# A decoder layer: the order of splits, loads and the output projection, and added matmuls in TensorE's gaps

**Profile.** The page is one execution under the profiler, slowest core; times in us unless marked ns, Lnnn a source line. Parts: engine busy times, 40 slices in busy tenths (PEclk is TensorE's granted clock), DMA queues, the critical chain, the costliest instruction groups (busy, mean ns, idle before and its releaser), DMA issues.

```text
span 1316.6 us, 16323 instructions
## 1 busy us (share of the span) xinstructions
PE 1225.2 (93%) x6536; PEld 579.1 (44%) x6536; DVE 375.5 (29%) x921; ACT 202.3 (15%) x334; POOL 39.0 (3%) x62
## 2 busy tenths in 40 slices
PE   7999999989879999999999898989899898989996
PEld 6994456676543343343333233333323233333332
DVE  3646542471353122121121302122020202112123
ACT  4442320121130110100101010110101011010101
POOL 2201000000010000000000000000000000000001
PEclk8999999999889999999999999999999999999998
DMA  9985687387939999999999999999999999999994
GB/s 327 251 271 183 200 252 275 128 328 292 408 136 407 426 427 427 427 428 430 427 427 428 428 426 431 427 427 429 427 425 431 427 427 429 427 425 430 425 426 171
DMA packets 62628, 485.08 MB, mean 368 GB/s; under 512 B 6176, under 2 KB 6516, under 8 KB 34336
## 3 DMA queue, kind: packets, MB, share of 16 engines
q1 hardware_dynamic: 58720, 469.46, 87.7%
q0 software_dynamic: 3872, 15.12, 3.6%
HBM read 479.40 MB, written 5.17 MB: 368 GB/s over the span
## 4 chain that ended last, share of the span: by engine, by line
PE 62%; DMA 31%; DVE 4%; ACT 1%; SPq 1%; issue 1%; DVEq 0%; ACTq 0%
PE ps L2003 27%; DMA ring<-in_w_gate_up_dram 15%; DMA late<-in_w_gate_up_dram 13%; PE ps L1611 10%; PE ps L2061 6%; PE ps L1644 5%; PE ps L2043 5%; DMA ring<-in_cache_mem_v_dram 1%; PE ps L1975 1%; PE ps L1778 1%; PE ps L2069 1%; DMA ring<-in_w_out_dram 1%; DMA ring<-in_w_in_dram 1%; PE ps L1796 1%; DVE arena L1224 1%
## 5 line engine op out<-in xcount | busy, mean ns | idle before, releaser
L2003 PE MATMUL ps<-ring,arena 128*64 128x512 f32 x1536 | 360.0, 600 | 13.8 <-DMA ring<-in_w_gate_up_dram 13.8
L1513 DVE TENSOR_TENSOR arena<-arena,ps 128x264 f32<-128x264 f32 x128 | 55.1, 431 | 574.3 <-PE ps L2061 574.3
L2003 PEld LDWEIGHTS ps<-ring,arena 128*64 128x64 f32 x1536 | 98.8, 136 | 199.2 <-issue 160.6
L2043 PE MATMUL ps<-ring,arena 128*64 128x512 f32 x768 | 171.3, 595 | 12.4 <-DMA ring<-in_w_down_dram 12.4
L2043 PEld LDWEIGHTS ps<-ring,arena 128*64 128x64 f32 x768 | 53.7, 137 | 116.3 <-issue 104.0
L957 ACT ACTIVATE arena<-arena 128x512 f32<-128x512 f32 x32 | 20.2, 632 | 470.6 <-DVE arena L1496 470.6
L2061 PE MATMUL ps<-arena 128*128 128x264 f32 x256 | 91.2, 438 | 0.0
L1611 PE MATMUL ps<-arena,ring 128*128 128x256 f32 x384 | 88.8, 386 | 2.2 <-DMA ring<-in_w_out_dram 0.8
L2003 PE MATMUL ps<-late,arena 128*64 128x512 f32 x384 | 90.0, 596 | 0.0
L2061 PEld LDWEIGHTS ps<-arena 128*128 128x128 f32 x256 | 38.1, 188 | 103.9 <-issue 103.9
L1644 PE MATMUL ps<-x_split,w_split 128*128 128x264 f32 x384 | 73.9, 293 | 7.4 <-DVE arena L1001 5.2
(11 more groups left out here) (301 smaller groups left out, 980.4 us busy)
## 6 DMA issues: line engine op xcount, KB each, us to landing
ring<-in_w_gate_up_dram SPq DMA_DIRECT2D x96, 2048.0 KB, 33.8
ring<-in_w_down_dram SPq DMA_DIRECT2D x48, 2048.0 KB, 34.4
late<-in_w_gate_up_dram SPq DMA_DIRECT2D x16, 2048.0 KB, 33.8
arena<-in_w_gate_up_dram SPq DMA_DIRECT2D x16, 1024.0 KB, 31.7
late<-in_w_gate_up_dram SPq DMA_DIRECT2D x16, 1024.0 KB, 34.2
late<-in_w_down_dram SPq DMA_DIRECT2D x8, 2048.0 KB, 35.3
ring<-in_w_in_dram SPq DMA_DIRECT2D x12, 1024.0 KB, 16.4
ring<-in_cache_mem_k_dram SPq DMA_DIRECT2D x8, 1024.0 KB, 6.1
```

The source lines that it names most:

```text
L1513: nc.vector.tensor_tensor(xT[:, c, :], xT[:, c, :], ps[:, 2 + c % 2, 0:T], ALU.add).then_inc(e_y_out, 1)
L2003: ins = mm(ps[64 * j:64 * j + 64, 6 * a + gu, :], x, w[:, D * gu + 512 * j:D * gu + 512 * j + 512], start=(c < 0), stop=(c == 7), skip_gro ...
L2043: ins = mm(ps[64 * j:64 * j + 64, 4 + half, :], x, w[:, kk, 512 * half:512 * half + 512], start=(m == 0), stop=(m == 7), skip_group_check= ...
```

**Timings so far.**

| what | value |
|---|---|
| kernel, median of 3 runs | 1320.03 us (1319.01 to 1320.47) |
| profiled execution: its own time, its span | 1318.35 us, 1316.6 us |
| TensorE busy, whole span | 1225.2 us (93%) |
| mean granted TensorE clock | 0.984 |
| 420 to 460 us (experts): TensorE busy, clock, DMA | 40.00 of 40.00 us, 1.00, 427 GB/s |
| 370 to 380 us: TensorE busy, clock, DMA | 3.66 of 10.00 us, 0.55, 2 GB/s |
| VectorE, remainder of one weight piece at 13.94 us | 1.21 us |
| 8 f32 matmuls of 512 columns (16 records) at 104.07 us | 7.06 us |
| chain of waits: output projection's first weights | from 181.59 us, 8.34 us |

**Reference program.**

```python
def layer_tail(x, mixed, mem_k, mem_v, w_out, ...):
    x = layer_norm(DEEPNORM_ALPHA * x + mixed @ w_out, ln1_g, ln1_b)
    x = layer_norm(DEEPNORM_ALPHA * x + memory_attention(x, mem_k, mem_v, w_mem_q, w_mem_o), ln2_g, ln2_b)
    x = layer_norm(DEEPNORM_ALPHA * x + moe_ffn(x, w_router, ...), ln3_g, ln3_b)
    return x
...
        gb, u, q, k, v = split_projection(y_p, w_in[l])
        conv_out = gb * short_conv(u_pad, w_conv[l])
        attn_out = dilated_attention_prompt(q, k, v, rel_bias_table).reshape(B, S, ATTN_WIDTH)
...
        y_p = layer_tail(y_p, jnp.concatenate([conv_out, attn_out], axis=-1), mem_k, mem_v, *tail_w)
...
        attn_out = dilated_attention_sample(q, k, v, cache_win_k[l], cache_win_v[l],
                                            rel_bias_table).reshape(DB, DS, ATTN_WIDTH)
...
        y_s = layer_tail(y_s, jnp.concatenate([conv_out, attn_out], axis=-1), cache_mem_k[l], cache_mem_v[l],
                         *tail_w)
```

**Modification.** ScalarE rounds all eight columns of x ahead of the first weight piece, and VectorE makes all remainders of x ahead of the weights'. The small transposes come one block of the input projection later, and VectorE's copies of them stand behind three more weight remainders. The first two blocks of the output projection are loaded ahead of the last four sample rows' values. The first tile of its first half is computed ahead of the last head's values. TensorE gets matmuls of 512 columns, whose results nobody reads, in four gaps: three ahead of the input projection, three and one in the second norm, eight ahead of the gather.

```diff
-XSTART = 5
+XSTART = 7
...
-    s += [("wv", b) for b in range(NS)]
-    s += [("wout", i) for i in range(4)] + [("wmq", i) for i in range(4)]
+    s += [("wv", b) for b in range(4)] + [("wout", i) for i in range(2)]
+    s += [("wv", b) for b in range(4, NS)] + [("wout", i) for i in range(2, 4)]
+    s += [("wmq", i) for i in range(4)]
...
-                if c == XSTART + 1:
-                    low_parts(0, 1)
-            low_parts(1, 2)
+            low_parts(0, 2)
...
             low_parts(2, 4)
-            dve.wait_ge(s_const, 48)
-            dve.wait_ge(s_bt, 1)
...
+
+            def bias_turned():
+
+                dve.wait_ge(s_const, 48)
+                dve.wait_ge(s_bt, 1)
...
             low_parts(5, 7)
+            bias_turned()
+            low_parts(7, 8)
             bias_rest(2 * NX, 1, 2)
-            low_parts(7, 9)
+            low_parts(8, 9)
...
+            def stay_dense(n, out):
+
+                for _ in range(n):
+                    mm(out, ident, ident.unsqueeze(1).broadcast_to((P, 4, P)), start=True, stop=True)
...
+            pe.wait_ge(s_xT_out, 1)
+            stay_dense(3, ps[:, XBANK[4], :])
             pe.wait_ge(s_xlo, DC)
             pe.wait_ge(s_xT_out, 4)
             for i in range(6):
                 win_half(i)
-                if i == 1:
+                if i == 2:
                     small_turns()
...
-            for step in range(H + 2):
+            for step in range(H + 1):
...
+                    if k == 1 and t == 0:
+                        stay_dense(1, ps[:, 7, :])
...
-            pe.wait_ge(s_dn_out, 32)
+
+            def last_values():
+                values(H - 1)
+                scores_turned(0, H)
+
+            pe.wait_ge(s_av_out, 4)
+            dense_half("wout", 0, out_columns, {0: last_values, 3: lambda: sample_probs(0, H)})
             pe.wait_ge(s_av_out, H)
-            scores_turned(0, H)
-            dense_half("wout", 0, out_columns, {3: lambda: sample_probs(0, H)})
...
-            layer_norm(1)
+            layer_norm(1, lambda: stay_dense(3, ps[:, 7, :]))
...
             ins.then_inc(s_rt, 1)
+            stay_dense(8, ps[:, 0, :])
```

More of the change, by code:

```diff
@@ L1012, in _ @@
             low_parts(2, 4)
-            dve.wait_ge(s_const, 48)
-            dve.wait_ge(s_bt, 1)
[L1015 to L1019, removed]
+            def bias_turned():
+                dve.wait_ge(s_const, 48)
+                dve.wait_ge(s_bt, 1)
+                nc.vector.tensor_copy(b_row[0:H, :], ps[0:H, 4, 0:384]).then_inc(s_bt_out, 1)
+                nc.vector.tensor_copy(bsm, ps[:, 5, 0:2 * H].rearrange("p (c h) -> p c h", c=2)).then_inc(s_bt_out, 1)
+                nc.vector.tensor_copy(bself[0:NS * H, :], ps[0:NS * H, 5, 32:33]).then_inc(s_bt_out, 1)
+                nc.vector.tensor_copy(stT, ps[:, 6, 0:32].rearrange("p (c n) -> p c n", c=2)).then_inc(s_bt_out, 1)
+                nc.vector.tensor_copy(par, ps[:, 6, 32:32 + 6 + 4 * DC]).then_inc(s_bt_out, 1)
             def rows_out(k, dst, n, width):
```

**Forecast.** TensorE was taken to be busy or waited for in nearly all of the front, with a gapless expert stage behind. Savings summed to 12.9 us, taken as 12 for small misfits: 1308 us, range 1304.5 to 1312.

**After the run.** Run time went down by 1.0%.

The changed kernel takes 1305.84 us (median of 4 runs, 1304.69 to 1307.69). The kernel before, measured beside it, takes 1319.62 us (4 runs, 1319.01 to 1320.47). The ratio is 0.9899 with a 95% interval of 0.9883 to 0.9914, a gain of 13.8 us between the medians. The profiled execution of after has a span of 1302.9 us (1316.6 before) and a mean granted clock of 0.998 (0.984 before).

What follows compares the result with a forecast made beforehand.

Steps and rivals of the forecast that it cites:

- a saving in front moves the end one for one: Expert stage behind the front runs at 427 GB/s without gap, first weights landed, so front savings shorten the whole equally.
- Start: Input projection: with x rounded first it begins near 14.1 instead of 15.94, 1.8 us saved; a warm clock saves 1.5 more.
- three dense products fill the wait: Ahead of the input projection: products of about 0.88 us each fill TensorE's wait, saving 1.5 us on the first 96 records.
- Small transposes: TensorE's 2.2 us idle there goes with VectorE ahead on remainders, plus 1.4 from the half clock after: 3.6 us.
- Output projection: Its first tile (2.2 us) covers the wait for the last head, and its weights no longer gate: about 1.7 us.
- Second norm: The router behind it, 5.50 us at clock 0.67, becomes about 3.6: 1.9 us saved.
- Gather: Ahead of the experts: 5.7 us at clock 0.57 becomes about 3.3, 2.4 us saved.
- The way to the other side: Filling products run at half clock and delay TensorE, adding about 8 us; with a late value load, near 1324; slower: chance 0.03.

**Why the prediction was right, and where a term was off.**

The forecast was 1308 us, within 1304.5 to 1312; measured were 1305.84 us. The main cause of the gain is that TensorE reaches the first expert product 14.24 us earlier (368.89 us instead of 383.13) and that the expert stage behind it keeps its length (934.01 us, 933.47 before). About half of the gain is the order of work and half the matmuls added in gaps: with the added matmuls taken away, all else changed, the ratio to the kernel before was 0.995 instead of 0.9899 (the profiles of before and after and of this kernel give the matmuls 8.4 of the 13.7 us).

The forecast that a saving in front moves the end one for one was right. In eight profiles of seven kernels (before twice, after, and five in which parts of the change were undone or a product was added to before), the first expert product lay anywhere between 368.89 and 383.99 us, and from there to the end it was 933.47 to 934.40 us each time. In after the DMA engines are nearly idle during the gather (share 0.02 from 364.36 to 367.50 us), so the experts' first weights had landed, as the forecast assumed.

Start, forecast 1.8 us from rounding x ahead of the weights and 1.5 us from a warm clock: the projection starts at 14.29 us instead of 15.94, 1.65 earlier. The order gives 1.53 of this, in every profile: from the first rounding of weights to the projection it is 2.52 or 2.53 us with the new order and 4.04 or 4.05 with the old. In the profile of after the projection runs at clock 1.00 from the start: its first 96 records take 11.97 us (14.29 to 26.26) instead of 13.43, which is 1.46. Without the added matmuls the clock was 0.50 again from 14 to 20 us. But the step that three dense products fill the wait does not hold in each execution. In the profile of the kernel with only the output projection put back, whose start is that of after, the first weights came 1.05 us later, TensorE stood 1.97 us behind the three products, the clock was 0.50 from 16.4 to 19.6 us, and the first stage took 1.54 us longer than in after. In the three other profiles with the added products the clock stayed at 1.00, so the 1.5 us of a warm start came in three of four.

Small transposes, forecast 3.6 us: the idle time and the half clock behind them are gone, and with the old start put back alone they return and the first stage is 4.51 us longer, 1.90 of it the later start and 2.6 the rest, 1.0 below the forecast. A wait was missed: ScalarE now comes earlier to the rounding of the gate biases, while they are still being loaded (they land at 23.55 us), the weight piece behind them waits, and TensorE stands 0.7 us at 26.3. With that wait counted, 2.6 + 0.7 is near the 3.6. In two profiles with the new order in which the projection began later, at 14.97 us (no added matmuls) and 15.35 us (output projection put back), TensorE did not have this wait. The whole first stage was forecast 6.9 us shorter; it is 5.77 shorter than in the first profile of before and 7.06 shorter than in a second one.

Output projection, forecast 1.7 us. The stage from the first memory projection to the sample rows' values is 3.72 us shorter in the profile of after than in the first one of before, and that reading, which I first took for the part's worth, fell. It holds a wait of 0.84 us and about 1.7 us of slow matmuls behind it, which the second profile of the unchanged kernel does not have. Against that profile the stage gains 1.14 us; with this part alone put back as before it lost 1.44. So the term of the sum was somewhat too large for these two, and too small for the first profile. The load order is the half that must not be left out: with the load order alone put back, TensorE stood 2.27 us at the first tile and the stage lost 2.31 us. The sample rows' values, now loaded later, did not delay TensorE: no wait stands before them.

Second norm, forecast 1.9 us: the router's logits take 3.73 us instead of 5.50, and the stage that ends ahead of them is another 0.7 shorter. Gather, forecast 2.4: the rest of the stage from router to experts gives 4.02 - 1.77 = 2.25. Without the added matmuls this stage took 26.89 us against 21.98.

The way to the other side, that the added products themselves run slow and delay the real work, did not come: the eight ahead of the gather take 7.1 us at clock 1.00 and end 1.1 us before the gather's last input is ready.

The sum of the terms was 12.9 us, and 0.9 was taken off for misfits. The stages sum to 13.70 in the profiles, the medians differ by 13.8, and the interval of the ratio is 11.3 to 15.4 us; the discount was not needed, but 12 is within that interval. That the sum came so near is in part luck: it left out the wait for the gate biases and the 0.7 us ahead of the router, and took the warm start as certain. Nor can single terms be judged closer than 1 to 2.6 us from one pair of profiles: against the second profile of before, of the same span, the stages give 7.06, 1.14, 1.00, 4.49 and 0.01 us, again 13.70 together.

**What to carry to other kernels.**

Cut the span at a few fixed places and compare the stages of several profiles; where a later stage keeps its length in all of them (933.47 to 934.40 us here), a saving ahead of it is the whole saving. Reorder two engines' work only with the arrival of what either waits for at hand: one of these changes needed the loads moved too, and another met a load that had not landed. Before a slow stretch is booked as a steady cost, look at a second profile of the same kernel: here 2.6 us of one stage were in one and not in the other.

**What the runs showed of the hardware.**

The half clock does not come in the same places in each execution of one program. In the two profiles of the kernel before, equal in span (1316.6 us), it followed the small transposes until about 36.5 us in one and past 39 us in the other (72 records in 10.42 and 11.82 us), and only one had it at 190 us (32 records in 8.86 and 7.10 us). The Trainium skill, page "TensorE: Matmul & The Clock Gate", section "What's actually happening", calls the number of slow matmuls at a kernel's start run-variable for the same kernel. These two profiles agree, in places further in.

Nor does the length of a single wait tell whether the clock falls. Behind a wait of 2.27 us at 181.3 us (load order alone put back) and one of 2.33 us between the added products and the input projection (start alone put back) the clock stayed at 1.00. Behind one of 1.97 us at that second place (output projection alone put back) it went to 0.50, and in the first profile of before it fell to 0.52 behind waits of 0.55, 0.50 and 0.84 us between short matmuls. In the second profile of before, with the waits of 0.55 and 0.50 us and without that of 0.84, it stayed at 1.00. What else tells these cases apart was not tried.
